# A decoder step on eight cores: the order of the shared projections, the own projections and the recurrence levels

### Which function is being tuned?

```python
h = rmsnorm(x, g_norm)
z = h @ w_in
(cq, ckv_raw, kr, z_a, f_raw, qb_raw, i_raw, z_b, qc_raw, z_c, g_raw) = split(z)
q = rmsnorm(cq, g_q) @ w_uq               # latent attention
ckv, k_pe = rmsnorm(ckv_raw, g_kv), rope(kr, pos)
o_a = attend(q_nope, q_pe, ckv, k_pe)
f = lb + (1 - lb) * sigmoid(f_raw)        # recurrence: S = f*S + (1-f) v
o_b, s_new = hgrn2_recurrence(silu(qb_raw), 1 - f, log(f), i_raw, s0)
o_c = cross_attn(qc_raw, mem_k, mem_v)    # memory
y = x + sum(sigmoid(g) * (o * silu(z)) @ w_branch) @ w_out
```

### Which lines change?

The first two stretches become one. Decay blocks are projected first (24 thirds), then the rotary block (two) and the two latent blocks (six). All 35 early own blocks lie after the 24 decay thirds; six merge groups (12 own blocks, `LATE` to `LATE` + 11, where `LATE` is 35; eight of them stood behind the memory blocks before) lie between the rotary and latent thirds and the recurrence levels; two merge groups stay at the end. The own ring has three places where the second stretch had five. Shared blocks use banks 0 to 2 only (before, two sets in turns), levels and turns banks 3 to 5, and all groups ahead of the memory ones the banks 6 and 7. The query latents are summed, rooted and scaled within the steps. The bf16 copy of the memory tokens moves to ScalarE, the folding of their squares (three additions) to GpSimd; the memory values' turn stands between the last two merge groups, behind the normed recurrence output. The diff, cut to its core:

```diff
-GROUPS += [("merge gate", 2)] * 2 + [("memory key", 2)] * 2 + [("memory value", 2)] * 2 + [("merge gate", 2)] * 6
+GROUPS += [("merge gate", 2)] * 6 + [("memory key", 2)] * 2 + [("memory value", 2)] * 2 + [("merge gate", 2)] * 2
+        ORDER = list(range(B_F, ALL_BLOCKS)) + [B_KR] + list(range(B_LAT, B_KR))
+        KR_AT, LAT_AT = HB, HB + 1
-        ring_at = [own_at + W * i for i in range(IN_USE)] + [late_at, late_at + W]
+        ring_at = [own_at + W * i for i in range(IN_USE)]
-            return 6 if g < EARLY_GROUPS else 4 + 2 * ((g - EARLY_GROUPS) % 2)
+            return 6 if g < MEMORY_GROUPS[0] else 6 * ((g - MEMORY_GROUPS[0]) % 2)
+        def bank_user(g):
+            return max((j for j in range(g) if group_bank(j) == group_bank(g)), default=None)
-                pe.wait_ge(s_gs, g if g <= EARLY_GROUPS else g - 1)
+            if k == FIRST[g] and bank_user(g) is not None:
+                pe.wait_ge(s_gs, bank_user(g) + 1)
-        STEPS = [(b, p) for b in range(B_LAT, ALL_BLOCKS) for p in range(2 if b == B_KR else 3)]
-            return range(SPREAD * i // len(STEPS), SPREAD * (i + 1) // len(STEPS))
+        STEPS = [(n, p) for n in range(HB) for p in range(3)]
+            return range(EARLY * i // len(STEPS), EARLY * (i + 1) // len(STEPS))
...
             def _(sp):
+                for i, (n, p) in enumerate(STEPS):
+                    if p == 1:
+                        weights(n + 2)
+                    for k in own_after(i):
+                        load_own(sp, k + IN_USE)
+                load_own(sp, LATE + 3)
+                weights(LAT_AT + 1)
+                load_own(sp, LATE + 4)
+                sp.wait_ge(s_kd, HB)
+                sp.wait_ge(s_st, HB - 1)
+                sp.dma_start(levels, c_levels).then_inc(s_lev, 16)
+                load_own(sp, LATE + 5)
+                load_own(sp, LATE + 6)
+                load_own(sp, LATE + 7)
+                sp.wait_ge(s_bl, LAT_AT + 2)
                 sp.dma_start(memT, mem_t).then_inc(s_mem, 16)
+                load_own(sp, LATE + 8)
+                load_own(sp, LATE + 9)
+                sp.wait_ge(s_bp, LAT_AT + 2)
                 sp.dma_start(kcos[0:64, :], c_kcos).then_inc(s_kcos, 16)
+                load_own(sp, LATE + 10)
                 sp.dma_start(stateNew, state_in).then_inc(s_sin, 16)
+                load_own(sp, LATE + 11)
+                for k in range(FIRST[M0], BLOCKS):
                     load_own(sp, k)
...
             def _(dve):
+                for i, (h, p) in enumerate(STEPS):
+                    if p == 2:
+                        keep_floor(h)
+                    blocks(own_after(i))
+                    if p == 2:
+                        decay(h)
+                follow(LATE)
+                keep_rotary()
+                low(LATE + 1)
+                dve.wait_ge(s_kt, HB)
+                summed(dve, EARLY_GROUPS)
+                follow(LATE + 2)
...
+                level(0)
+                follow(LATE + 3)
+                level(1)
+                keep_latent(0)
+                level(2)
+                follow(LATE + 4)
+                level(3)
+                follow(LATE + 5)
+                level(4)
+                follow(LATE + 6)
+                keep_latent(1)
+                level(5)
+                follow(LATE + 7)
+                level(6)
+                nc.vector.tensor_tensor(squaresKv[:, 0, :], squaresKv[:, 0, :], squaresKv[:, 1, :], ALU.add).then_inc(s_ks, 1)
+                follow(LATE + 8)
+                level(7)
+                follow(LATE + 9)
+                follow(LATE + 10)
                 for c in range(DC):
                     nc.vector.scalar_tensor_tensor(memLow[c], ..., ALU.mult, ALU.subtract).then_inc(s_ml, 1)
+                follow(LATE + 11)
...
             def _(pool):
+                low(LAT_AT)
+                pool.wait_ge(s_st, HB)
+                nc.gpsimd.memset(att, 0.0).then_inc(s_zero, 1)
+                low(LAT_AT + 1)
+                pool.wait_ge(s_kcos, 16)
+                nc.gpsimd.tensor_tensor(krT[0:64, :], krT[0:64, :], kcos[0:64, :], ALU.mult).then_inc(s_kpe, 1)
+                pool.wait_ge(s_sqm, 1)
+                n = DC * M // 2
+                while n > M:
+                    nc.gpsimd.tensor_tensor(squaresM[:, 0:n], squaresM[:, 0:n], squaresM[:, n:2 * n], ALU.add).then_inc(s_tree, 1)
+                    n //= 2
+                nc.gpsimd.tensor_tensor(squaresM[:, 0:M], squaresM[:, 0:M], squaresM[:, M:2 * M], ALU.add).then_inc(s_sqs, 1)
...
             def _(pe):
+                project(KR_AT, 0)
+                own_block(pe, LATE)
+                state(HB - 2)
+                project(KR_AT, 1)
+                own_block(pe, LATE + 1)
+                turn(HB - 1)
+                own_block(pe, LATE + 2)
+                project(LAT_AT, 0)
+                state(HB - 1)
+                own_block(pe, LATE + 3)
+                level(0)
+                project(LAT_AT, 1)
+                level(1)
+                project(LAT_AT, 2)
+                level(2)
+                own_block(pe, LATE + 4)
+                project(LAT_AT + 1, 0)
+                level(3)
+                own_block(pe, LATE + 5)
+                project(LAT_AT + 1, 1)
+                level(4)
+                own_block(pe, LATE + 6)
+                project(LAT_AT + 1, 2)
+                level(5)
+                own_block(pe, LATE + 7)
+                level(6)
+                own_block(pe, LATE + 8)
+                level(7)
+                feature_sums()
+                own_block(pe, LATE + 9)
+                own_block(pe, LATE + 10)
+                own_block(pe, LATE + 11)
+                turn_own()
+                memory_block(FIRST[M0])
+                memory_block(FIRST[M0] + 1)
+                memory_sums()
...
+                memory_block(FIRST[M0] + 6)
+                memory_block(FIRST[M0] + 7)
+                output_sums()
+                for k in blocks_of(LAST_GROUP - 1):
+                    own_block(pe, k)
+                turn_values()
+                for k in blocks_of(LAST_GROUP):
+                    own_block(pe, k)
```

More of the change, by code:

```diff
@@ L391, in build @@
         s_gp = sem("group_gated")
+        h_at = after_rec
+        work = Arena(h_at, after_h - 3 * W)
+        memHigh = rounded("memory_high", work.at, DC, M)
+        memLow = [rounded(f"memory_low{c}", work.at + DC * M + c * M, 1, M)[:, 0, :] for c in range(DC)]
+        work.at += 2 * DC * M
+        memBf = work.take(DC * M // 2).bitcast(BF16).rearrange("p (c m) -> p c m", c=DC)
+        memVT = work.take(HC, M)
+        kN = work.take(HB, 128)
+        kNew = work.take(HB, 128)
+        stateNew = work.take(HB, VB)
@@ new lines, in build @@
+        early3 = Arena(late_at + 2 * W + KVC * T, WORDS)
+        qcos = early3.take(2, OWN)
+        pages = early3.take(PAGES).bitcast(I32)
+        wq = [Arena(after_h - (3 - c) * W, after_h).take(8 * 128) for c in range(QC)]
+        wk = Arena(late_at + 2 * W, WORDS).take(KVC, BW)
+        wv_at = late_at + 3 * W
+        wv = Arena(wv_at, WORDS).take(KVC, BW)
+        wkT = [Arena(late_at + W * c, WORDS).take(HA, 128) for c in range(KVC)]
+        s_wq = sem("query_weights_loaded")
+        s_wk = sem("key_weights_loaded")
@@ L513, in _ @@
+                for j in range(2):
+                    act.wait_ge(s_mt, 1)
+                    nc.scalar.copy(mvN[:, j, :], bank(3 + j)).then_inc(s_me, 1)
+                activate_group(act, LAST_GROUP - 1)
             @block.vector
@@ L566, in blocks @@
-                        own_low(dve, nc.vector, k + IN_USE)
-                def keep_latent(b):
-                    dve.wait_ge(s_bp, b - B_LAT + 1)
-                    nc.vector.tensor_tensor(spans_of(ckvT[:, b - B_LAT, :]), three(3 * (b - B_LAT)), spans_of(rstd), ALU.mult)\
-                        .then_inc(s_be, 1)
+                        follow(k)
+                        if k == FIRST[3]:
+                            dve.wait_ge(s_root2, 1)
+                            chain.link(nc.vector.reciprocal(rstdQ, rstdQ))
+                            for c in range(QC):
+                                nc.vector.scalar_tensor_tensor(cqT[:, c, :], cqT[:, c, :], vec[:, V_Q + c:V_Q + c + 1], rstdQ,
+                                                               ALU.mult, ALU.mult).then_inc(s_qs2, 1)
@@ new lines, in _ @@
+                dve.wait_ge(s_root2, 2)
+                latent_scale(0)
+                low(FIRST[M0] + 1)
+                dve.wait_ge(s_rootm, 1)
+                chain.link(nc.vector.reciprocal(rstdM, rstdM))
+                memory_kept(M0)
+                latent_scale(1)
+                low(FIRST[M0] + 2)
+                low(FIRST[M0] + 3)
+                memory_kept(M0 + 1)
+                latent_scale(2)
+                chain.link(nc.vector.memset(blockOnes, 0.0))
+                for a in range(2):
```

(10 more changed lines are left out.)

926 lines of the change are left out of this document (402 added, 524 removed).

### What does the profiler show before the change?

How to read it: one execution, slowest core, us unless ns; L and a number is a source line. 1 busy time by engine, 2 the same in 40 slices (tenths; PEclk the granted TensorE clock), 3 DMA queues, 4 the chain that set the end, 5 groups by cost and what they waited for, 6 DMA issues and landing times. The chain is left out here.

```text
span 576.0 us, 8628 instructions; the slowest of 8 cores (562.0 to 576.0 us)
## 1 busy us (share of the span) xinstructions
PE 509.1 (88%) x3633; PEld 451.6 (78%) x3633; DVE 310.1 (54%) x406; ACT 216.2 (38%) x315; POOL 100.2 (17%) x78
## 2 busy tenths in 40 slices
PE   4879999999999999997649898987999489999965
PEld 3657899999999999997548897877975267667955
DVE  3886303465655456656288986346725165342733
ACT  4836212343333323325291316224435043220442
POOL 0740002022212212200200400001005600000740
PEclk9998999999999999999857898778999789999978
DMA  8905305345442253224870337503506930810701
GB/s 217 300 2 145 111 0 140 119 110 147 120 136 85 66 148 104 77 89 130 223 232 34 93 127 243 161 0 88 150 1 160 323 121 1 269 43 0 260 0 40
DMA packets 23768, 69.32 MB, mean 120 GB/s; under 512 B 3153, under 2 KB 5489, under 8 KB 23601
## 3 DMA queue, kind: packets, MB, share of 16 engines
q1 hardware_dynamic: 22034, 63.53, 36.3%
q0 software_dynamic: 1408, 4.72, 2.4%
q10 hardware_dynamic: 288, 0.52, 0.2%
HBM read 65.42 MB, written 2.29 MB: 118 GB/s over the span
## 5 line engine op out<-in xcount | busy, mean ns | idle before, releaser
L271 DVE TENSOR_TENSOR own_weights_low<-sb,own_weights_high 128x1024 bf16<-128x1024 f32 x59 | 73.0, 1247 | 80.8 <-ACT own_weights_high L267 80.7
L267 ACT CAST own_weights_high<-sb 128x1024 fp32r<-128x1024 f32 x59 | 61.5, 1049 | 127.8 <-PE ps L328 84.0
L324 PE MATMUL ps<-own_h_parts,own_weights_high 128*128 128x272 f32 x408 | 66.6, 309 | 9.1 <-ACT own_weights_high L267 4.1
L324 PEld LDWEIGHTS ps<-own_h_parts,own_weights_high 128*128 128x128 f32 x408 | 59.5, 203 | 11.2 <-ACT own_weights_high L267 4.3
L702 PE MATMUL ps<-h_low,weights_high 128*128 128x344 f32 x264 | 44.2, 323 | 0.0
L702 PE MATMUL ps<-h_high,weights_high 128*128 128x344 f32 x264 | 44.1, 323 | 0.0
L702 PEld LDWEIGHTS ps<-h_high,weights_high 128*128 128x128 f32 x264 | 41.6, 188 | 0.1
L702 PEld LDWEIGHTS ps<-h_low,weights_high 128*128 128x128 f32 x264 | 41.5, 188 | 0.0
L702 PE MATMUL ps<-h_high,weights_low 128*128 128x344 f32 x240 | 40.2, 323 | 0.0
L633 POOL TENSOR_TENSOR weights_low<-raw_weights,weights_high 128x1024 fp32r<-128x1024 f32 x10 | 23.9, 2388 | 88.6 <-PE ps L702 79.8
L702 PEld LDWEIGHTS ps<-h_high,weights_low 128*128 128x128 f32 x240 | 37.7, 188 | 0.0
(11 more groups left out here) (316 smaller groups left out, 924.7 us busy)
## 6 DMA issues: line engine op xcount, KB each, us to landing
sb<-w_own SPq DMA_DIRECT2D x51, 512.0 KB, 5.0
sb<-w_branch SPq DMA_DIRECT2D x24, 256.0 KB, 6.4
raw_weights<-w_all SPq DMA_DIRECT2D x11, 512.0 KB, 4.9
sb<-w_mem SPq DMA_DIRECT2D x8, 512.0 KB, 8.8
sb<-w_out SPq DMA_DIRECT2D x8, 512.0 KB, 8.9
tokens<-x_t SPq DMA_DIRECT2D x7, 516.0 KB, 10.9
value_weights<-w_all SPq DMA_DIRECT2D x3, 512.0 KB, 11.9
sb<-w_uq SPq DMA_DIRECT2D x3, 512.0 KB, 5.9
```

The lines of the kernel that those rows point to most:

```text
L267: nc.scalar.copy(ownHigh[k % IN_USE], ring[RING_PLACES[k]]).then_inc(s_ohi, 1)
L271: engine.tensor_tensor(ownLow[k % IN_USE], ring[RING_PLACES[k]], ownHigh[k % IN_USE].bitcast(F32), ALU.subtract)\
L324: nc.tensor.matmul(out, ownHigh[k % IN_USE][:, c, :], hParts[:, c, :], start=c == 0, stop=False, skip_group_check=True)
```

### How long did it take before?

| | |
|---|---|
| runs shown | 578.05, 578.46, 579.89 us; median 578.46 |
| profiled execution | 577.82 us; span of its slowest core 576.0 us |
| spans of the cores | 562.0 to 576.0 us |
| busy on the slowest core: TensorE | 509.1 us, 88% |
| TensorE's weight loads | 451.6 us, 78% |
| VectorE | 310.1 us, 54% |
| ScalarE | 216.2 us, 38% |
| GpSimd | 100.2 us, 17% |

### What happened to the run time?

New time over old: 0.9882, so faster.

The changed kernel takes 571.3 us in the median (569.2 to 573.1, four runs), the kernel before 578.25 on the same chip: a ratio of 0.9882, 95% interval 0.9848 to 0.9916, about 6.9 us less. The forecast was 573.5.

The account below looks back on a forecast made before the run. TensorE was taken to bound the part up to 400 us, by in-order waits on three other queues. Waits +1.4 and clock -6 gave -4.6 us: 577.8 - 4.6 = 573.2, stated as 573.5, range 569 to 577.

Parts of the forecast that it names:

- Six border waits: Decay steps: six pairs of own blocks straddle a group border, each waiting 1.54 us for VectorE's sum; 9.2 us.
- Rotary block: After the rotary products: the third own block waits for a sum queued behind VectorE's rotary keep; 5.0 us (4 to 6).
- Level 7: Before level 7: VectorE's update stands behind the low part of block 45, whose load is late; 3.0 us (0 to 6).
- the collision with GpSimd: At level 7: GpSimd's rotary table product lengthens a VectorE low part; 1.4 us added to the load wait.
- Behind the levels: After the levels: waits of 1.2 (border), 1.0 (memory low parts), 3.1 (memory sums), 5.1 (turn of memory values), 0.6 us (end).
- Waits together: Sum of TensorE's waits in the joined stretch: 29.6 us, against 27.9 and 0.3 before; 1.4 more.
- Clock: Cost of cycles not granted from 256 to 400 us: 20 to 14 us, 6 less, as thirds stand beside the levels.
- The places that were to pay for it: Rotary block, level 7, memory sums and end: lowered clock after each long wait, costing about 4 us.
- a sign named for "wrong": Listed signs: waits before most levels, thirds waiting for weights, thirds at 1.2 GHz, a changed ScalarE wait in the attention stage.
- The loose end: Attention stage, core 3: ScalarE stands still 14.53 us, unexplained; left as it is, widening the range by some us.
- VectorE late at every level: Rival at the eight levels: updates queue behind low parts, sums and keeps, 2 us a level; 585 us, chance 0.25.
- Nearly everything hidden: Rival for the joined stretch: thirds hide nearly all waits, 29 us against 48, 19 less; 559 us, chance 0.13.

Follow-up runs that it names:

- the sum first: Changed kernel with both blocks of the first late group run earlier, so VectorE sums them ahead of its rotary keep: 562.1 us, 582.8 for the kernel before.
- the first experiment: Changed kernel with the six latent thirds run ahead of all eight levels, one own block beside each level: 575.0 us, 582.8 for the kernel before.
- held loads: On the kernel of the first experiment, memory tokens, masks, key rotation and late own blocks load only after the last latent third: 587.1 us, 580.2 for the kernel before.
- key and output: On the changed kernel with three reorderings (548.6 us): GpSimd's rotary key product behind the memory squares, output sums one memory block earlier; 545.0 us, state outputs wrong.
- the last experiment: On the kernel with three reorderings, key and output and spaced gathers: last states begun where they were, in words of their own; ratio 0.9117, median 542.7 us.

### Why the prediction came out as it did

Sign and size came out (573.5 forecast, 571.3 measured, within the range of 569 to 577), but the size is better than the sum behind it, and in part that is luck: 4.6 us less were forecast for the stretch, and it became 10.3 shorter in the mean and 8.9 on the slowest cores, of which the medians show 6.9. The places of the waits were where the walk had put them; some sizes and one reason were wrong.

- *Six border waits*: all six are there, at the pairs that were named. 9.2 us forecast, 6.3 measured (0.60, 2.43 and four of 0.82): the 1.54 of the earlier trace rows was too dear a model, since VectorE there made a low part first (1.23 us, ending as the sum starts). Something like it happens once here, at 8|9, behind a decay block.
- *Rotary block*: 5.0 forecast, 4.37 measured, by the cause that was named; the sum first removes it.
- *Level 7*: 3.0 for the load plus 1.4 for the collision with GpSimd, 1.7 to 3.7 measured, 2.5 in the mean of the cores. The step that failed is the plus. The two exclude each other: while the load is late, VectorE has nothing to do when GpSimd multiplies; once the load is early, the update or the low part ahead of it runs into it, and the wait stays at 2.4 us on core 3. The price of the collision was 1.5 to 2.2 us, not 1.4. The update starts 0.2 us after GpSimd's product of 2.51 and ends 0.56 behind it. The Trainium skill, page "SBUF — State Buffer", section "Who interferes with whom", has a VectorE instruction with two SBUF inputs and a GpSimd instruction that reads SBUF contend for a pair of ports that is an exclusive lock. The trace agrees.
- *Behind the levels*: border 1.2 forecast, 0.82; memory low parts 1.0, 2.2; memory sums 3.1, 1.8 to 3.4; turn 5.1, 4.0; end 0.6, 0.3.
- *Waits together*: 29.6 forecast, 23.0 in the mean and 24.1 on core 0. "1.4 more" was 5.4 less. Half of the 6.8 between them is the border waits, the rest mostly level 7 and the turn.
- *Clock*: 20 to 14 forecast, 19.3 to 13.3 measured. The size was right and the reason for it not: "since thirds now stand beside the levels" fell with the first experiment, where they don't and the half clock is 14.6. The stretch at 1.2 GHz around levels 0 and 1 followed the waits behind the border, and held loads bring it back. The places that were to pay for it came: on core 0 half clock holds for 6.8 us from the rotary block's wait on and for 3.4 each behind level 7, the memory sums and the turn. By the first of these a sign named for "wrong" appeared once, the first latent third, in part at 1.2 GHz: 5.40 us, where the other five take at most 4.05.
- *The loose end*: named, left as it was, and dearer than any term of the sum. The slowest cores of the two profiled executions take the same 53.2 us there; on others of cores 0 to 3 it took part of the gain.

Of the rivals, VectorE late at every level did not come: levels 0 to 6 wait for nothing. Nearly everything hidden did not come either, though the later kernels show that it could have, with the order changed: 3.7 us of waits are left in the last one.

### What carries over to other kernels?

Where two stretches are joined, look first at what runs ahead across the place where the border was, the loads and casts, and only then at which work now stands beside which. Walk the queues to find each wait, but price a wait by the instruction that it is for and not by a like wait elsewhere, and don't add two causes of which one removes the other. When a gain in one stretch doesn't reach the end on some cores, compare the cores: a standstill on some of them can hide it, and spreading a burst of gathers can be worth more than the change.

### What did the runs show of the hardware?

Sixteen gathers issued back to back by GpSimd, 1.2 us apart, hold up VectorE, ScalarE and TensorE on cores 0 to 3 for 4 to 18 us in the profiled executions of nine kernels above that issue them so (key and output left out, where two other cores had a lower clock there), and cores 4 to 7 for 0.2 us at most, with the same program. With the later pairs 1.3 to 4.6 us apart they don't. Engines stand there whose work is released in the trace (VectorE in the kernel after, ScalarE before).

Which four cores it is doesn't seem to follow from their numbers: on the chip of the last experiment the kernel before has its longer spans on cores 4 to 7 instead, by 7 us or more in the mean of the four in all eleven executions. No trace of these executions was kept that could show the standstill itself. Why only four cores, and what is held, no run here settles.
